# First input rows and first weights loaded in 256 KB parts, both token tiles through each quarter

**Trace summary.** The page is one execution under the profiler, slowest core; times in us unless marked ns, Lnnn a source line. Parts: engine busy times, 40 slices in busy tenths (PEclk is TensorE's granted clock), DMA queues, the critical chain, the costliest instruction groups (busy, mean ns, idle before and its releaser), DMA issues.

```text
span 965.0 us, 13586 instructions
## 1 busy us (share of the span) xinstructions
PE 952.2 (99%) x5480; PEld 832.2 (86%) x5480; DVE 673.2 (70%) x813; ACT 528.1 (55%) x657; POOL 263.7 (27%) x390
## 2 busy tenths in 40 slices
PE   8999999999999999999999999999999999999996
PEld 8888888899987888888888888888999888888885
DVE  5786756788798664656777775668787976465666
ACT  5654446567974544535456444563889454453551
POOL 6139994010341000000140699911013200000000
PEclk9999999999999999999999999999999999999999
DMA  9956655484245755655476665554723575665641
GB/s 300 298 175 185 205 177 175 124 234 147 88 131 192 245 175 191 202 175 201 148 234 233 193 200 175 182 184 150 205 88 111 166 246 177 196 196 177 195 151 44
DMA packets 133134, 175.45 MB, mean 182 GB/s; under 512 B 4337, under 2 KB 117073, under 8 KB 133073
## 3 DMA queue, kind: packets, MB, share of 16 engines
q1 hardware_dynamic: 130608, 166.85, 54.1%
q0 software_dynamic: 2464, 7.74, 2.6%
HBM read 173.51 MB, written 1.05 MB: 181 GB/s over the span
## 4 chain that ended last, share of the span: by engine, by line
PE 95%; DVE 3%; DMA 1%; issue 0%; ACT 0%; SPq 0%; DVEq 0%
PE bank L1723 30%; PE bank L1726 16%; PE bank L1684 14%; PE bank L1685 14%; PE bank L1686 14%; PE bank L1689 2%; PE bank L2026 1%; DVE xtok L1361 1%; PE bank L1995 1%; PE bank L1983 1%; PE bank L2069 1%; DMA raw<-in_ffn_w_gate 1%; PE bank L2006 1%; PE bank L2048 1%; DVE bn L1380 0%
## 5 line engine op out<-in xcount | busy, mean ns | idle before, releaser
L1141 DVE TENSOR_TENSOR wlo<-raw,whi 128x2048 fp32r<-128x2048 f32 (+1 forms) x156 | 362.7, 2332 | 109.6 <-ACT whi L719 108.9
L1723 PE MATMUL bank<-xT,whi 128*128 128x512 f32 x1280 | 319.9, 392 | 0.0
L719 ACT ACTIVATE whi<-raw 128x2048 fp32r<-128x2048 f32 (+1 forms) x156 | 295.7, 1898 | 8.5 <-DMA raw<-in_ffn_w_up 4.5
L1723 PEld LDWEIGHTS bank<-xT,whi 128*128 128x128 f32 x1280 | 232.3, 189 | 43.1
L1726 PEld LDWEIGHTS bank<-xT,wlo 128*128 128x128 f32 x1280 | 174.6, 190 | 12.5
L1726 PE MATMUL bank<-xT,wlo 128*128 128x256 f32 x1280 | 178.5, 282 | 0.0
L1684 PE MATMUL bank<-whi,act_hi 128*128 128x512 f32 x376 | 149.3, 397 | 0.0
L1685 PE MATMUL bank<-wlo,act_hi 128*128 128x512 f32 x376 | 146.8, 390 | 0.0
L1686 PE MATMUL bank<-whi,act_lo 128*128 128x512 f32 x376 | 146.7, 390 | 0.0
L782 ACT ACTIVATE gs<-bank 128x512 f32<-128x512 f32 x40 | 23.9, 597 | 156.4 <-PE bank L1726 156.3
L546 POOL TENSOR_SCALAR xtok<-xn 128x1024 f32<-128x1024 f32 x10 | 15.3, 1526 | 306.4 <-DVE xn L1395 306.4
(11 more groups left out here) (320 smaller groups left out, 1209.5 us busy)
## 6 DMA issues: line engine op xcount, KB each, us to landing
raw<-in_ffn_w_up SPq DMA_DIRECT2D x44, 1024.0 KB, 5.4
raw<-in_ffn_w_down SPq DMA_DIRECT2D x44, 1024.0 KB, 4.9
raw<-in_ffn_w_gate SPq DMA_DIRECT2D x43, 1024.0 KB, 5.3
raw<-in_w_in SPq DMA_DIRECT2D x8, 1024.0 KB, 5.5
raw<-in_w_out SPq DMA_DIRECT2D x8, 1024.0 KB, 4.9
raw<-in_w_in SPq DMA_DIRECT2D x12, 512.0 KB, 5.4
raw<-in_w_in SPq DMA_DIRECT2D x4, 780.0 KB, 4.5
lngb<-in_ln_g POOLq DMA_DIRECT2D x6, 512.0 KB, 4.1
```

Of the source, the lines that this page charges most:

```text
L719: A.activation(body(whi, n), body(raw, n), ACT.Copy).then_inc(hi_done, 1)
L1141: V.tensor_tensor(body(wlo, n), body(raw, n), body(whi, n).bitcast(F32), ALU.subtract).then_inc(lo_done, 1)
L1723: T.matmul(bank[bnk + ft][:, :], hi[:, k, c], xT[:, k, :, :].rearrange("p a n -> p (a n)"), start=k == 0, stop=False)
```

**Starting point.**

- time, median of 3 runs (lowest to highest): 966.82 us (966.62 to 967.16)
- span of the profiled execution: 965.0 us
- busy TensorE, VectorE, ScalarE, GpSimd: 99%, 70%, 55%, 27%
- chain that ended last, TensorE's share: 95%
- granted TensorE clock, start to end: full in every slice

**Computes.**

```python
def swiglu(x, w_gate, w_up, w_down):
    return (jax.nn.silu(x @ w_gate) * (x @ w_up)) @ w_down

for l in range(DEPTH):                       # DEPTH = 2, D_MODEL = 1024, SEQ = 256, D_FF = 2816
    x = layer_norm(ALPHA * x + 0.5 * swiglu(x, ffn1_w_gate[l], ffn1_w_up[l], ffn1_w_down[l]), ...)
    x = layer_norm(ALPHA * x + hybrid_mixer(x, ...), ...)
    x = layer_norm(ALPHA * x + 0.5 * swiglu(x, ffn2_w_gate[l], ffn2_w_up[l], ffn2_w_down[l]), ...)
```

**Modification.** The first two input loads (512 KB) and the two halves of the first gate piece become eight loads of 256 KB in another order, and the first up piece is loaded in two halves. The four parts of the input rows go in the order tile 0 columns 0 to 511, tile 1 columns 0 to 511, tile 0 columns 512 to 1023, tile 1 columns 512 to 1023. TensorE takes both token tiles through a quarter before the next; for the first two quarters and tile 0, the products with the high weights stand ahead of a transpose, and those with the low weights behind it. ScalarE and VectorE take rows and quarters in a matching order.

```diff
-            for t in range(TT):
-                sp.dma_start(xtok[:, t, :], rows_in[:, t, :]).then_inc(x_loaded[t], 16)
-                sp.dma_start(first[:, 4 * t:4 * t + 4, :], gate_w[0][0, 0][:, 4 * t:4 * t + 4, :])\
-                    .then_inc(raw_loaded[0] if t else half_loaded, 16)
+            x_part(0)
+            gate_quarter(0)
+            x_part(1)
+            gate_quarter(1)
+            x_part(2)
+            x_part(3)
+            gate_quarter(2)
+            gate_quarter(3)
+            for h in range(2):
+                sp.dma_start(second[:, 4 * h:4 * h + 4, :], up_w[0][0, 0][:, 4 * h:4 * h + 4, :])\
+                    .then_inc(raw_loaded[1] if h else half_loaded, 16)
...
+        X_PARTS = ((0, 0), (1, 0), (0, 1), (1, 1))
...
             x_hi(0)
-            act.wait_ge(half_loaded, 16)
+            act.wait_ge(quarter_loaded[0], 16)
             quarter_in(0, 0)
+            x_hi(1)
+            act.wait_ge(quarter_loaded[1], 16)
             quarter_in(0, 1)
-            x_hi(1)
-            act.wait_ge(raw_loaded[0], 16)
-            quarter_in(0, 2)
-            quarter_in(0, 3)
             x_hi(2)
             x_hi(3)
+            act.wait_ge(quarter_loaded[2], 16)
+            quarter_in(0, 2)
+            act.wait_ge(raw_loaded[0], 16)
+            quarter_in(0, 3)
...
             x_lo(0)
             quarter_rest(0, 0)
+            x_lo(1)
             quarter_rest(0, 1)
-            x_lo(1)
+            x_lo(2)
+            x_lo(3)
             quarter_rest(0, 2)
             quarter_rest(0, 3)
-            x_lo(2)
-            x_lo(3)
...
             fill(6)
-            pe.wait_ge(x_loaded[0], 16)
-            turn_x(0, 0)
-            turn_x(0, 1)
+            turn_x(0)
             fill(3)
...
+                def rows_high(n, t, cols, part):
+
+                    hi, tok = piece(whi, n, 8, PC), slice(t * P, (t + 1) * P)
+                    for k in part:
+                        T.matmul(bank[TOK_BANKS[t]][:, cols], xT_hi[:, k, tok], hi[:, k, :], start=k == 0, stop=False)
+                        T.matmul(bank[TOK_BANKS[t]][:, cols], xT_lo[:, k, tok], hi[:, k, :], start=False, stop=False)
+
+                def rows_low(n, t, cols, part):
+
+                    lo, tok = piece(wlo, n, 8, PC), slice(t * P, (t + 1) * P)
+                    for k in part:
+                        T.matmul(bank[TOK_BANKS[t]][:, cols], xT_hi[:, k, tok], lo[:, k, :], start=False, stop=False)
...
                         pe.wait_ge(x_in_lo, 1)
-                        rows(g, 0, gc, range(0, 2))
-                        pe.wait_ge(x_loaded[1], 16)
-                        turn_x(1, 0)
-                        rows(g, 0, gc, range(2, 4))
+                        pe.wait_ge(quarter_hi, 1)
+                        rows_high(g, 0, gc, range(0, 2))
+                        turn_x(1)
+                        pe.wait_ge(quarter_lo, 1)
+                        rows_low(g, 0, gc, range(0, 2))
                         pe.wait_ge(x_in_lo, 2)
+                        rows(g, 1, gc, range(0, 2))
+                        pe.wait_ge(quarter_hi, 2)
+                        rows_high(g, 0, gc, range(2, 4))
+                        turn_x(2)
+                        pe.wait_ge(quarter_lo, 2)
+                        rows_low(g, 0, gc, range(2, 4))
+                        rows(g, 1, gc, range(2, 4))
+                        turn_x(3)
+                        pe.wait_ge(x_in_lo, 3)
                         rows(g, 0, gc, range(4, 6))
-                        turn_x(1, 1)
+                        pe.wait_ge(x_in_lo, 4)
+                        rows(g, 1, gc, range(4, 6))
                         rows(g, 0, gc, range(6, KD))
-                        pe.wait_ge(x_in_lo, 3)
-                        rows(g, 1, gc, range(0, 4))
-                        pe.wait_ge(x_in_lo, 4)
-                        rows(g, 1, gc, range(4, KD)).then_inc(pieces_used, 1)
+                        rows(g, 1, gc, range(6, KD)).then_inc(pieces_used, 1)
                         rows(u, 0, uc).then_inc(ly.tok_ready, 1)
                         rows(u, 1, uc).then_inc(pieces_used, 1)
```

More of the change, by code:

```diff
@@ L251, in sem @@
             return ctx.enter_context(nc.semaphore(name))
-        x_loaded = [sem(f"x_loaded{t}") for t in range(TT)]
+        x_loaded = [sem(f"x_loaded{e}") for e in range(4)]
+        quarter_loaded = [sem(f"quarter_loaded{k}") for k in range(3)]
         const_pool = sem("const_pool")
@@ L389, in quarter, with x_cols @@
             return (slice(None), n, slice(2 * k * PC, (2 * k + 2) * PC))
+        X_PARTS = ((0, 0), (1, 0), (0, 1), (1, 1))
         def x_rows(e):
-            return (slice(None), slice(4 * (e % 2), 4 * (e % 2) + 4), slice((e // 2) * P, (e // 2 + 1) * P))
+            t, b = X_PARTS[e]
+            return (slice(None), slice(4 * b, 4 * b + 4), slice(t * P, (t + 1) * P))
+        def x_cols(e):
+            t, b = X_PARTS[e]
+            return (slice(None), t, slice(512 * b, 512 * b + 512))
         block = ctx.enter_context(nc.Block())
@@ L400, in _, with x_part, gate_quarter @@
             rows_in = x[0].rearrange("(t p) n -> p t n", p=P)
-            first = piece(raw, 0, 8, PC)
-            for t in range(TT):
-                sp.dma_start(xtok[:, t, :], rows_in[:, t, :]).then_inc(x_loaded[t], 16)
-                sp.dma_start(first[:, 4 * t:4 * t + 4, :], gate_w[0][0, 0][:, 4 * t:4 * t + 4, :])\
-                    .then_inc(raw_loaded[0] if t else half_loaded, 16)
+            first, second = piece(raw, 0, 8, PC), piece(raw, 1, 8, PC)
+            def x_part(e):
+                sp.dma_start(xtok[x_cols(e)], rows_in[x_cols(e)]).then_inc(x_loaded[e], 16)
+            def gate_quarter(k):
+                sp.dma_start(first[:, 2 * k:2 * k + 2, :], gate_w[0][0, 0][:, 2 * k:2 * k + 2, :])\
+                    .then_inc(raw_loaded[0] if k == 3 else quarter_loaded[k], 16)
+            x_part(0)
[9 more added lines that the diff above has]
+                    .then_inc(raw_loaded[1] if h else half_loaded, 16)
             def load(n, src, k, width, cols=slice(None)):
@@ L453, in ffn @@
                     gate(0)
-                up(0)
+                    up(0)
                 for q in range(1, PAIRS):
@@ L550, in _ @@
                 else:
-                    for t in range(TT):
-                        pool.wait_ge(x_loaded[t], 16)
+                    for e in range(4):
+                        pool.wait_ge(x_loaded[e], 16)
                     pool.wait_ge(x0_transposed, 4)
@@ L735, in _ @@
             x_hi(0)
-            act.wait_ge(half_loaded, 16)
+            act.wait_ge(quarter_loaded[0], 16)
             quarter_in(0, 0)
+            x_hi(1)
+            act.wait_ge(quarter_loaded[1], 16)
             quarter_in(0, 1)
-            x_hi(1)
-            act.wait_ge(raw_loaded[0], 16)
-            quarter_in(0, 2)
-            quarter_in(0, 3)
             x_hi(2)
             x_hi(3)
+            act.wait_ge(quarter_loaded[2], 16)
+            quarter_in(0, 2)
+            act.wait_ge(raw_loaded[0], 16)
+            quarter_in(0, 3)
+            act.wait_ge(half_loaded, 16)
+            quarter_in(1, 0)
+            quarter_in(1, 1)
             act.wait_ge(raw_loaded[1], 16)
-            for k in range(4):
-                quarter_in(1, k)
+            quarter_in(1, 2)
+            quarter_in(1, 3)
             for L in range(DEPTH):
@@ L1689, in turn, with turn_x @@
                 return T.transpose(dst, src, ident[:, :])
-            def turn_x(t, b):
+            def turn_x(e):
+                t, b = X_PARTS[e]
+                pe.wait_ge(x_loaded[e], 16)
                 for k in range(4):
-                    ins = turn(bank[X_BANKS[2 * t + b]][:, k * P:(k + 1) * P], xtok[:, t, (4 * b + k) * P:(4 * b + k + 1) * P])
+                    ins = turn(bank[X_BANKS[e]][:, k * P:(k + 1) * P], xtok[:, t, (4 * b + k) * P:(4 * b + k + 1) * P])
                 ins.then_inc(x0_transposed, 1)
```

**Estimate beforehand.** The prediction took TensorE to be bounded by operand preparation in the first 21 us; an earlier start and waits of 1.4 and 2.2 us left 2.2 us lost: 966.82 + 2.2 = 969.0 us, range 967.4 to 970.3.

**Effect.** About level: a run takes 0.35% more time than it did.

| | before | changed |
|---|---|---|
| time, median (lowest to highest, 5 executions each) | 966.82 us (966.62 to 967.46) | 970.53 us (969.11 to 970.80) |
| ratio of the times, 95% interval | | 1.0035 (1.0024 to 1.0046) |
| span of the profiled execution (its own time) | 965.0 us (966.62) | 967.4 us (969.11) |
| first product of the next gate piece | 20.83 us | 23.46 us |

The changed kernel is 3.7 us slower by the medians, and 2.4 us slower between the two profiled executions. Its five executions lie in two groups: 969.11 and 969.51 us at a mean granted clock of 0.997 and 0.998, and 970.53, 970.62 and 970.80 us at 0.996. The profiled one is of the first group, so its trace holds only the part of the loss that both groups share.

The account below looks back on a forecast made before the run.

Parts of the forecast that it names:

- a loss of over 0.2%: Whole kernel: slower by over 0.2%, chance 0.58; within 0.2% had 0.36, faster by over 0.2% had 0.06.
- The start: First high-weight products, no longer waiting for the first low quarter, start near 6.5 us instead of 7.43.
- The first wait: TensorE runs out near 7.8 us, resumes near 9.2 after the second row part's subtraction: a wait of 1.4 us.
- The second wait: TensorE, empty at about 12.4 us, waits 2.2 us for the third quarter, which ScalarE takes after the last row part.
- The loss reaches the end whole: After the first stretch TensorE is fed ahead and sets the pace, so the 2.2 us lost reach the end.
- The step that failed: Behind the second wait, from 14.6 us, the remaining 72 products take 8.6 us, to 23.1 instead of 20.83.
- The loads: The smaller first load can take away little, as TensorE waited only 0.25 us for the rows.

**Why the prediction was right on the mechanism and too low on the size.**

The prediction was 969.0 us with a range up to 970.3, and it held a loss of over 0.2% for the likeliest outcome; the median is 970.53, 0.35% above the kernel before by the ratio. The main cause of the loss is the new order of work: with that order alone, and the loads of the kernel before, the kernel took 969.80 us against 966.74, with the same waits of TensorE, 1.18 and 2.10 us, as the changed kernel (1.17 and 2.10). The larger wait comes from the place of the third quarter of the weights in the queues of ScalarE and VectorE. With the loads as changed and only ScalarE and VectorE taking the third and fourth quarter of the weights ahead of the last two row parts, it took 967.95 us against 966.80. Point by point:

- *The start.* The forecast had the first products at 6.5 us instead of 7.43. They started at 6.79 in one trace and 6.45 in another. Right; the difference is the pace of the first transposes (1.06 and 0.72 us for the four).
- *The first wait.* Forecast 1.4 us until 9.2; measured 1.17 us until 9.38. Right in size. It was laid to the second part's transposes standing behind products. That was only part of it: moved ahead of the products (with the quarters first in both kernels), they waited for their data until 7.00 us instead of starting at 7.37, and the time did not change (967.94 against 967.95 us). The forecast had no term for when the parts land.
- *The second wait.* Forecast 2.2 us until 14.6; measured 2.10 us until 14.76, and for the reason given: ScalarE takes the third quarter behind the last row part. Undoing that order alone put the next gate piece at 22.09 instead of 23.46 us. The page "PSUM — Partial Sum Buffer" of the Trainium skill, section "Engine vs sequencer instructions", says that the queues of ScalarE and VectorE are strictly first in, first out. The trace agrees: ScalarE stood idle for 0.79 us before 12.70 us although the third quarter, next in its queue, was there (with the same loads and the quarters first it was taken at 9.98).
- *The loss reaches the end whole.* Right: 2.63 us at the next gate piece, 2.4 us between the two spans. That this is near the 2.2 us forecast is in part luck: the start won 0.29 us less than forecast (0.64 against 0.93), and the two waits cost 0.33 us less (3.27 against 3.6).
- *The step that failed.* "From 14.6 the remaining 72 products take 8.6 us": the term for the products behind the long wait was sized at one pace, whatever the wait before it. In one trace they took 8.70 us (14.76 to 23.46). The executions of the changed kernel lie in two groups, 969.1 to 969.5 us and 970.2 to 970.8 us. In a traced one of the upper group these products took 10.19 us (14.41 to 24.60), as the granted clock fell to 0.50 behind the 2.10 us wait and stayed there until about 18 us. Six of ten executions of the changed kernel took 970.23 us or more, so the median holds this term, 1.49 us in that trace and about 1.2 us between the groups (970.53 - 969.31). With the waits filled by unused products all ten executions took 969.00 to 969.50 us, which leaves the loss through the order, 969.31 - 966.80 = 2.5 us, near the 2.2 forecast. A sum that puts a new pause of 2 us on TensorE should have had a row for the pace behind it. The page "TensorE: Matmul & The Clock Gate" of the Trainium skill, Part 1, says that the clock gate goes by how busy the engine has lately been, and lists two states, 1.2 and 2.4 GHz. The trace agrees: the granted clock is 1.00 from 12.4 to 14.8 us, where most of the wait lies, and 0.50 from 14.8 to 18.0.
- *The loads.* The forecast let them win up to 0.25 us. The first transposes did start 0.15 us earlier (4.32 against 4.47), but the parts came slower (290 GB/s from 4.5 to 7.4 us against 396). In the old order the loads alone cost 0.93 us (967.73 against 966.80; the 95% interval begins at no loss); in the new order they are off the path, since the waits end on work that follows from the order.

What stays open: with the third and fourth quarter taken first the kernel is still 1.15 us above the one before, and 1.1 with the early transposes besides. The wait of 1.17 us for the second part of the rows still stands in the first of these. Late data may be a cause of what remains, as two waits in the second end on loads (1.33 us of TensorE at 7.00, 0.99 us of ScalarE at 9.80); this is not shown, since that order was not run with the old loads.

**What to carry to other kernels.**

Where several engines prepare operands in fixed queues, draw each queue's order against the time at which each item is ready: an item that waits for another engine's later work blocks the ready one behind it, and that was worth 1.37 us here in the traces. When a change adds a pause on TensorE, price the pace behind it too, and look at the spread of several executions: a third of the loss was missing from the first trace here. Splitting a load to have its first bytes sooner pays only if the first bytes were what was waited for; the later parts may come later than before.

**What the runs showed of the hardware that was not expected.**

- Behind the 2.10 us pause the granted clock was 0.50 for 3.2 us in one trace and 1.00 in another of the same kernel; by the times, six executions of ten had the fall, and three of six of the kernel with the new order and the old loads, which has the same pause. With unused products in the waits, which left pauses of at most 1.21 us, there was none in ten, nor in eleven of the kernel that takes the third and fourth quarter of the weights first (longest pause in its trace 1.17 us), and none of 32 executions of the kernel before took more than 967.69 us.
- In the stretch from 4.5 to 7.4 us two kernels whose first eight loads are of 256 KB moved 254 and 290 GB/s, and the two with loads of 512 KB there moved 390 (with the new order) and 396 (the kernel before).
- The pace of the first transposes differs between executions of one kernel: four took 1.06 us in one trace and 0.72 in another, while the clock column shows 1.00 in both.
